# Forget gate in four column tiles, two more expert weights in spare room, and the last scatter in halves

### What is the reference?

```python
proj = jnp.einsum('bsd,dc->bsc', h, w_in)
z_pool, z_sg, z_conv, q, k, v, f_logit, gate_cols = jnp.split(proj, COL_SPLITS, axis=-1)   # f_logit: 4 columns
...
log_f = jax.nn.log_sigmoid((f_logit + b_f).astype(jnp.float32))
cum = jnp.cumsum(log_f, axis=1)                      # cum_k is its transpose
logits = jnp.einsum('bqhd,bkhd->bhqk', q_blk, k32) * scale
logits = logits + c_blk[..., None] - cum_k[:, :, None, :]
...
# mixture of experts; gc holds the routing gates, zero for experts a token doesn't use
a = jnp.einsum('td,edf->tef', tc, w1)
b = jnp.einsum('td,edf->tef', tc, w3)
hid = jax.nn.silu(a) * b * gc[:, :, None]
routed = jnp.einsum('tef,efd->td', hid, w2)
shared = jnp.einsum('tf,fd->td', jax.nn.silu(t @ sw1) * (t @ sw3), sw2)
x = x + gate_f * (routed + shared)
out = rms_norm(x, final_norm_g)
```

### What was edited?

The forget gate's weight block gets 32 columns per k-block (4 used, 28 zero). Its eight products go to four groups of 32 partitions, two products accumulated in each; ScalarE copies the result, and one matmul with a 0/1 matrix sums the four groups, placed between the two halves of unit 3. The spare tile is one slot wider, for w2 of the same expert of pair 7; w2 of the pair's other expert goes, half each, to two regions that the routing has finished with. The ring skips those loads. To make room, `give`, `pos` and `hidT_s` move to constants and other tiles not used any more. The semaphore `y_split` becomes one for each half, and the last scatter waits for each half by itself.

```diff
+        f_tiles = sig[:, 0, 0:T]
-        give = sb("give", [P, 2, P])
+        give = const[:, C_AT["mask"]:C_AT["mask"] + 2 * P].rearrange("p (r t) -> p r t", r=2)
-        spare = sb("spare", [P, 2, UNIT])
+        spare = sb("spare", [P, 3, UNIT])
+        pos = const[:, C_AT["upper"]:C_AT["upper"] + P].rearrange("p (b e) -> p b e", b=TB)
-        hidT_s = cm(TB, 2, P)
+        hidT_s = x_sb[:, 0, 0:4 * P].rearrange("p (b j t) -> p b j t", b=TB, j=2)
+        spare_half = [gate_m, flat2]
...
     # SyncE, the loads
-                    sp.wait_ge(w2_used[r], use)
-                    for e in range(2):
-                        load_2(r, e, it)
+                    if not (spared and r == SPARE_PAIR % 2):
+                        sp.wait_ge(w2_used[r], use)
+                        for e in range(2):
+                            load_2(r, e, it)
...
                         sp.dma_start(spare[:, w, :], w13_src[w][2 * SPARE_PAIR]).then_inc(spare_landed, 16)
+                    sp.dma_start(spare[:, 2, :], w2_src[2 * SPARE_PAIR]).then_inc(spare_landed, 16)
...
+            for j in range(2):
+                sp.wait_ge(*[(S["picked_done"], TB), (S["pair_gates"], 1)][j])
+                sp.dma_start(spare_half[j], w2_src[2 * SPARE_PAIR + 1][:, j * D:(j + 1) * D]).then_inc(spare_landed, 16)
             with sp.Fori(1, SPARE_PAIR // 2) as it:
...
     # ScalarE
             read_unit(2)
+            act.wait_ge(S["f_half"], 1)
+            act.activation(f_tiles[:, :], bank[7][:, 0:T], ACT.Copy).then_inc(S["f_tiled"], 1)
...
             act.wait_ge(S["sh_T"], 1)
+            act.wait_ge(S["x2_top"], 1)
...
     # VectorE
-            dve.tensor_scalar(fz[:, 0, :], bank[7][0:HEADS, 0:T], par[0:HEADS, P_AT["b_f"]:P_AT["b_f"] + 1], None,
+            dve.tensor_scalar(fz[:, 0, :], bank[7][0:HEADS, T:2 * T], par[0:HEADS, P_AT["b_f"]:P_AT["b_f"] + 1], None,
                               ALU.add).then_inc(S["f_read"], 1)
...
-                        dve.tensor_tensor(y_out[:, cols], bank[B_Y[hf]][:, :], gate_f[:, cols], ALU.mult).then_inc(S["y_split"], 1)
+                        dve.tensor_tensor(y_out[:, cols], bank[B_Y[hf]][:, :], gate_f[:, cols], ALU.mult)\
+                           .then_inc(S["y_high" if hf else "y_low"], 1)
...
     # TensorE
+            def forget_sum():
+                pe.wait_ge(S["f_tiled"], 1)
+                mm(bank[7][0:HEADS, T:2 * T], cn("fold_f"), f_tiles[:, :]).then_inc(S["f_done"], 1)
...
                 for m in range(2):
+                    if m and between:
+                        between()
...
             for k in range(KD):
-                ins = mm(bank[7][0:HEADS, 0:T], wf[:, k, :], hT[:, k, :], k == 0, k == KD - 1)
-            ins.then_inc(S["f_done"], 1)
-            channels(3, ("mix", 3))
+                ins = mm(bank[7][32 * (k % 4):32 * (k % 4) + 32, 0:T], wf[:, k, :], hT[:, k, :], k < 4, k >= 4)
+            ins.then_inc(S["f_half"], 1)
+            channels(3, ("mix", 3), forget_sum)
...
                     if spared:
-                        pe.wait_ge(spare_landed, 32)
+                        pe.wait_ge(spare_landed, 80)
...
                     if not first:
-                        pe.wait_ge(S["y_split"], 2 * n)
+                        pe.wait_ge(S["y_low"], n)
+                        pe.wait_ge(S["y_high"], n)
...
-                    pe.wait_ge(w2_landed[r], (step + 1) * 32)
+                    pe.wait_ge(w2_landed[r], step * 32 + (0 if late else 32))
...
-                                ins = mm(bank[B_Y[hf]][side, :], turned[:, r, j, side],
-                                         ring[:, 6 * r + 4 + q % 2, j * D + hf * 512:j * D + (hf + 1) * 512], j == 0, j == 1)
+                                w2 = ring[:, 6 * r + 4 + q % 2, j * D:(j + 1) * D]
+                                if spared:
+                                    w2 = spare_half[j] if q % 2 else spare[:, 2, j * D:(j + 1) * D]
+                                ins = mm(bank[B_Y[hf]][side, :], turned[:, r, j, side], w2[:, hf * 512:(hf + 1) * 512], j == 0, j == 1)
...
-            last = passes * (2 * PAIRS)
             pe.wait_ge(S["give_read"], passes * PAIRS)
-            pe.wait_ge(S["y_split"], last)
             for hf in range(2):
+                pe.wait_ge(S["y_high" if hf else "y_low"], passes * PAIRS)
                 scatter(1, hf, stop=True).then_inc(S["sum_done"], 1)
```

More of the change, by code:

```diff
@@ L88 @@
 CONST = {"ident": 128, "upper": 128, "strict": 128, "ones": 256,
-         "fold": 64, "inv": 512, "iota": CAP, "thr": 3, "mask": 384}
+         "fold": 64, "fold_f": HEADS, "inv": 512, "iota": CAP, "thr": 3, "mask": 384}
 C_AT, C_W = {}, 0
@@ L101 @@
     P_W += _w
-MISC = {"wf": KD * HEADS, "sg_w": HEADS * P, "pool_w": 2 * P, "sg_g": BW, "sg_beta": BW, "sg_bias": 2 * T}
+MISC = {"wf": KD * 32, "sg_w": HEADS * P, "pool_w": 2 * P, "sg_g": BW, "sg_beta": BW, "sg_bias": 2 * T}
 M_AT, M_W = {}, 0
@@ L161, in mi @@
             return misc[:, M_AT[name]:M_AT[name] + MISC[name]].rearrange(pattern, **kw)
-        wf = mi("wf", "p (k h) -> p k h", h=HEADS)
+        wf = mi("wf", "p (k h) -> p k h", h=32)
         sgw = mi("sg_w", "p (h t) -> p h t", h=HEADS)
@@ L256, in decoder_layer @@
         score, sel, gt, eq = cr(TB, E), cr(TB, E), cr(TB, E), cr(TB, E)
-        pre, picked, pos, gates = cr(TB, E), cr(TB, E), cr(TB, E), cr(TB, E)
+        pre, picked, gates = cr(TB, E), cr(TB, E), cr(TB, E)
         cm = carver(gate_m, D)
@@ L283, in decoder_layer @@
             final_in c_sig c_rep x_sq x_var x_rstd xn_done xT_done ada_done ada_read col_done acc_step ac_done h_done
-            unit_done f_done f_read exp_f cum_done cum_rows  conv_done
+            unit_done f_half f_tiled f_done f_read exp_f cum_done cum_rows  conv_done
             q_done k_done tv_done sigv_done v_var v_rstd vn_done tu_done sigu_done
@@ L292, in decoder_layer @@
             take_built pair_gates gate_mm slot_gated gathered gath_read first_read sig1_done th_done hid_done turn_done turn_read
-            sw2_gated give_read y0_done y_split pos_next sum_done x3_sq x3_var x3_rstd fin_done stored""".split()
+            sw2_gated x2_top give_read y0_done y_low y_high pos_next sum_done x3_sq x3_var x3_rstd fin_done stored""".split()
         S = {n: sem(n) for n in names}
@@ L1150, in begin_unit, with channels @@
                 return bank[B_UNIT[i % 2]], unit(u).rearrange("p (k n) -> p k n", k=KD)
-            def channels(i, u):
+            def forget_sum():
+                pe.wait_ge(S["f_tiled"], 1)
+                mm(bank[7][0:HEADS, T:2 * T], cn("fold_f"), f_tiles[:, :]).then_inc(S["f_done"], 1)
+            def channels(i, u, between=None):
                 b, w = begin_unit(i, u)
                 for m in range(2):
+                    if m and between:
+                        between()
                     for k in range(KD):
@@ L1432, in body @@
                                 side = slice(CAP * q, CAP * (q + 1))
-                                ins = mm(bank[B_Y[hf]][side, :], turned[:, r, j, side],
-                                         ring[:, 6 * r + 4 + q % 2, j * D + hf * 512:j * D + (hf + 1) * 512], j == 0, j == 1)
+                                w2 = ring[:, 6 * r + 4 + q % 2, j * D:(j + 1) * D]
+                                if spared:
+                                    w2 = spare_half[j] if q % 2 else spare[:, 2, j * D:(j + 1) * D]
+                                ins = mm(bank[B_Y[hf]][side, :], turned[:, r, j, side], w2[:, hf * 512:(hf + 1) * 512], j == 0, j == 1)
                         ins.then_inc(w2_used[r] if hf else S["y0_done"], 1)
-            spare_w = spare[:, :, :].rearrange("p w (k f) -> p w k f", k=KD)
+            spare_w = spare[:, 0:2, :].rearrange("p w (k f) -> p w k f", k=KD)
             for use in range(SPLIT):
@@ L1447, in _ @@
                 tb, hf = k // 2, k % 2
-                mm(bank[B_OUT[k]][:, :], ident, x_sb[:, tb, hf * 512:(hf + 1) * 512], False, False)
+                ins = mm(bank[B_OUT[k]][:, :], ident, x_sb[:, tb, hf * 512:(hf + 1) * 512], False, False)
+                if k == 0:
+                    ins.then_inc(S["x2_top"], 1)
             pe.wait_ge(S["sw2_gated"], 2)
@@ L1483, in constants @@
     c["iota"][:] = np.arange(CAP)
+    c["fold_f"][:] = i % 32 == np.arange(HEADS)
     c["fold"][:] = i % E == np.arange(E)
@@ L1498, in lay_out @@
     par = np.concatenate(cols + [b_f], 1)
-    wf = inp["w_in"][0][:, COL["f"]:COL["f"] + HEADS].reshape(KD, P, HEADS).transpose(1, 0, 2).reshape(P, KD * HEADS)
+    wf = inp["w_in"][0][:, COL["f"]:COL["f"] + HEADS].reshape(KD, P, HEADS).transpose(1, 0, 2)
+    wf = np.pad(wf, ((0, 0), (0, 0), (0, 32 - HEADS))).reshape(P, KD * 32)
     sg_w = inp["sg_w"][0].transpose(2, 0, 1).reshape(P, HEADS * P)
```

### Where does the old version spend its time?

One profiled execution on the slowest core, in us unless ns is written; L12 is line 12 of the kernel. 1 busy time (PEld: TensorE's weight loads), 2 busy tenths in 40 slices (PEclk: granted clock), 3 DMA queues, 4 the chain that ended last, 5 costly groups with the idle time before them and its releaser, 6 DMA issues.

```text
span 781.5 us, 12179 instructions
## 1 busy us (share of the span) xinstructions
PE 749.1 (96%) x5000; PEld 386.0 (49%) x5000; DVE 284.5 (36%) x750; ACT 133.9 (17%) x280; POOL 8.6 (1%) x22
## 2 busy tenths in 40 slices
PE   4799999999999998999999999999999999998995
PEld 2478888888886454333333333333333333333332
DVE  1108584764556486212223122220222212212214
ACT  3213230200000332112111121110111112111112
POOL 0200001000000000000000000000000000000000
PEclk9999999999999999999999999999999999999998
DMA  9999535886959584999999999999999999999981
GB/s 339 378 348 364 186 108 192 265 268 217 307 192 419 210 332 155 421 423 421 419 419 420 420 421 421 421 421 396 403 421 421 421 420 421 421 421 421 422 337 55
DMA packets 73425, 271.31 MB, mean 347 GB/s; under 512 B 4424, under 2 KB 33232, under 8 KB 48416
## 3 DMA queue, kind: packets, MB, share of 16 engines
q1 hardware_dynamic: 71664, 264.26, 86.1%
q0 software_dynamic: 1408, 6.20, 2.2%
q10 hardware_dynamic: 304, 0.13, 0.1%
HBM read 269.51 MB, written 1.05 MB: 346 GB/s over the span
## 4 chain that ended last, share of the span: by engine, by line
PE 83%; DMA 11%; DVE 2%; SPq 2%; ACT 1%; issue 1%; DVEq 0%; ACTq 0%
PE bank L1104 81%; DMA ring<-exp_w_dram 8%; DMA ring<-ada_w_dram 2%; SPq L359 1%; PE bank L1422 1%; DMA reg<-reg 1%; SPq L362 1%; DVE h_hT L1095 0%; DVE reg L945 0%; PE bank L1177 0%; ACT L587 0%; ACT h_hT L612 0%; ACT h_hT L473 0%; PE bank L1289 0%; DVE top L929 0%
## 5 line engine op out<-in xcount | busy, mean ns | idle before, releaser
L1104 PE MATMUL bank<-ring,h_hT 128*32 128x512 f32 (+2 forms) x2112 | 255.3, 586 | 5.6 <-DMA ring<-exp_w_dram 4.8
L1104 PEld LDWEIGHTS bank<-ring,h_hT 128*32 128x32 f32 (+1 forms) x2112 | 83.7, 114 | 161.7 <-issue 148.2
L1104 PE MATMUL bank<-h_hT,ring 128*128 128x256 f32 x704 | 157.1, 383 | 1.8 <-ACT h_hT L473 1.8
L1104 PEld LDWEIGHTS bank<-h_hT,ring 128*128 128x128 f32 x704 | 134.7, 192 | 20.9 <-ACT h_hT L473 2.0
L1104 PE MATMUL bank<-ring,const_misc 128*32 128x512 f32 x1024 | 116.5, 595 | 0.3
L1039 DVE TENSOR_TENSOR reg<-reg,bank 128x256 f32<-128x256 f32 x32 | 13.5, 421 | 220.6 <-ACT reg L627 220.6
L1063 DVE TENSOR_TENSOR y_out<-bank,reg 128x512 f32<-128x512 f32 x64 | 44.2, 691 | 86.9 <-PE bank L1104 86.9
L627 ACT ACTIVATE reg<-bank 128x256 f32<-128x256 f32 x32 | 12.3, 384 | 329.6 <-PE bank L1104 329.6
L1104 PE MATMUL bank<-y_out,give 64*128 64x512 f32 x256 | 63.6, 615 | 0.8 <-DVE y_out L1063 0.8
L1104 PEld LDWEIGHTS bank<-ring,const_misc 128*32 128x32 f32 x1024 | 30.2, 110 | 64.1 <-issue 58.4
L1104 PE MATMUL bank<-take,h_part 128*128 128x256 f32 x288 | 50.2, 298 | 0.4 <-ACT h_hT L612 0.2
(11 more groups left out here) (226 smaller groups left out, 388.4 us busy)
## 6 DMA issues: line engine op xcount, KB each, us to landing
ring<-exp_w_dram SPq DMA_DIRECT2D x190, 1024.0 KB, 13.8
ring<-ada_w_dram SPq DMA_DIRECT2D x24, 1024.0 KB, 12.3
ring<-w_in_dram SPq DMA_DIRECT2D x24, 1024.0 KB, 12.4
ring<-w_branch_dram SPq DMA_DIRECT2D x4, 1024.0 KB, 12.9
ring<-w_out_dram SPq DMA_DIRECT2D x4, 1024.0 KB, 8.1
ring<-shared_w_dram SPq DMA_DIRECT2D x2, 1024.0 KB, 13.8
spare<-exp_w_dram SPq DMA_DIRECT2D x2, 1024.0 KB, 16.2
reg<-ada_bp_dram POOLq DMA_DIRECT2D x3, 512.0 KB, 8.4
```

What stands on the lines that cost most here:

```text
L1104: return pe.matmul(o, lhsT, rhs, start=start, stop=stop, skip_group_check=True)
```

### What were the times without the change?

| what | value |
|---|---|
| time, median of 3 runs | 784.32 us (782.82 to 784.68) |
| the profiled execution's own time | 783.69 us |
| its span in the profile | 781.5 us |
| PE (TensorE matmul) busy | 749.1 us (96%) |
| DVE (VectorE) busy | 284.5 us (36%) |
| ACT (ScalarE) busy | 133.9 us (17%) |
| read from memory | 269.51 MB, 346 GB/s over the span |
| chain that ended last | PE 83%, DMA 11% |
| granted TensorE clock, mean | 0.995 |

### Faster or slower?

Change in run time: -0.48%.

| | before | after |
|---|---|---|
| median, 5 runs each, same chip | 784.06 us (782.82 to 784.68) | 779.84 us (777.91 to 780.36) |
| the profiled execution's own time | 783.69 us | 780.33 us |
| its span | 781.5 us | 778.0 us |

The ratio is 0.9952, with a 95% interval of 0.9934 to 0.9971: 3.8 us faster, 2.3 to 5.2. A later set of 11 runs of the changed kernel gave 0.9954 (0.9937 to 0.9970).

A forecast was written before the change was run, and what follows sets the result against it. The prediction took TensorE as the limit where the change acts first. It summed 1.0 (gate less wider block) + 0.3 (tail) + 0.7 (last scatter) = 2.0 us gained, so 782.3 us, range 780.0 to 784.2 us.

The forecast's parts named there:

- The dry stretch swallows the lead: Expert stream: 2 MB less (5.0 us) only makes it idle sooner near 545 us, slots full; the late waits stay.
- The tail at the restart, 0.3 us: Expert stream near 545 us: 0.3 us gained for the tail of transfers that was still running.
- The forget gate, 1.2 us: Gate to logits: TensorE has 2.25 us less to do, but row transfers leave only 1.2 us earlier; 1.2 us gained.
- TensorE would then wait about 1.4 us: Logits: TensorE's wait for the gate's two row transfers grows from 0.31 to about 1.4 us.
- The forecast's way to a slower time: Row transfers beside saturated weight loads land 3.5 us later, attention on VectorE slips: 785.5 us; slower by over 0.3%, chance 0.07.
- The wider weight block, 0.2 us: Forget gate's weight block: its greater width costs 0.2 us, taken off the gate's 1.2 us.
- The last scatter, 0.7 us: End of kernel: the scatter's first half no longer waits for VectorE's second half of 0.70 us; 0.7 us saved.

### Why was the prediction near in its mechanisms and short in its size?

The kernel went from 784.06 to 779.84 us, ratio 0.9952 (0.9934 to 0.9971). The main cause is the forget gate: from its first matmul to the logits the traces show 1.7 us less (1.6 to 1.8 by the pair of traces taken), about half of it from row transfers that leave earlier and half from one that lands sooner. After it comes the last scatter, with 0.9 us. The spare room for w2 of pair 7, the largest part of the edit, brings 0.1 us in the traces. The forecast was 782.3 us with a range of 780.0 to 784.2. The measured median of 779.84 lies 0.16 us below the low end; the ratio applied to the 784.32 us that the forecast started from gives 780.6, just inside it. The gain was forecast at 2.0 us and measured at 3.8.

**The dry stretch swallows the lead: right, and it decides the case.** The prediction said that leaving 2 MB (5.0 us of transfers) out of the stream at pair 7 only makes the stream go idle sooner, as all slots are full near 545 us while TensorE works on the shared expert. With the w2 loads of pair 7 put back into the stream the kernel took 780.70 us against 780.48. With the same room filled by w2 of pair 23, behind the dry stretch, it took 775.84 us, and the seven late pairs (from 24 to 31) 99.12 us in place of 103.5. TensorE needs about 14.1 us for a pair (99.12 less 0.3 of waiting, over seven); the stream, when it is the limit, brings one every 14.9 us (pairs 28 and 29 of the changed kernel started 14.92 and 14.98 us after the one before). The stream loses 0.8 us of its lead in each pair, and gets it back when TensorE has other work or when a load is left out, but never above full slots. The prediction named only the stretch near 545 us; the lead was capped already near 392 us, where the share of the transfers fell to 0.00 for 2 us. The Trainium skill, page "DMA: Bandwidth & Descriptors", section "Anatomy of one DMA — SWDGE (gpsimd) path", says that DMA engines do not wait on semaphores, and that such a wait happens on the issuing sequencer before dispatch. The trace agrees: SyncE had waited 16.1 us for TensorE when it issued its next loads at 545.41 us, and the engines' share was 0.08 from 545 to 546 us.

**The tail at the restart, 0.3 us: too small to be seen.** The forecast gave this much for transfers still running when the stream restarts. The seven late pairs took 103.52 us with the room and 103.60 without it. Runs of the two kernels with the same mean granted clock lie 0.5 to 0.6 us apart, with two or three of each, which the scatter of single runs does not tell from 0.1.

**The forget gate, 1.2 us: the mis-sized term, 1.7 us measured.** That TensorE would not keep all of what it saves (2.25 us forecast, 3.62 - 1.07 - 0.59 = 2.0 measured) was right. The sizes: the sixteen instructions fell from 3.62 to 1.07 us (0.9 forecast), the summing matmul took 0.59 (0.45 forecast), and the gate's chain on VectorE and ScalarE again took 4.57 us. The gate was thus ready 1.6 us later (1.4 forecast), and the two small transfers that carry its rows to the logits left 0.9 us earlier after the gate's first matmul (1.2 forecast). All these go against the gain. What outweighed them is the landing of the second row transfer. The step "TensorE would then wait about 1.4 us" failed: it waited 0.51 us. The forecast had kept the transfer's time of 5.80 us from issue to landing without a reason, and it came out at 5.05: 0.9 from leaving earlier and 0.75 from landing sooner make the 1.6 us of this pair of traces. The forecast's way to a slower time, a landing 3.5 us later, did not come. In every trace with the new gate that transfer took 5.03 to 5.06 us, in every trace with the old one 5.75 to 5.93. With the old gate put back alone, the way from the gate to the logits took 18.07 us again, against 16.31 and 16.32. And the gain is kept: from the logits to the transposed hidden values of pair 24 it took 589.0 us in both traces of the changed kernel, and 589.1 and 589.3 before. Why the transfer lands sooner at its new moment no run settles. The Trainium skill, page "DMA: Bandwidth & Descriptors", section "Issuing engines are not separate DMA queues", says that transfers from different issuing engines run on the same 16 engines and interleave; a transfer whose time depends on the moment would fit that. But the mean share of those engines was 1.07 during the 5.80 us and 1.08 during the 5.05 us, so the load as such does not tell the two apart, and no run tests it. For the matmuls themselves, the Trainium skill's page "TensorEngine Tiling (Array Packing)", section "Key Properties", says that tiles operate independently; the trace agrees, with a factor of 3.62 / 1.07 = 3.4 for four tiles.

**The wider weight block, 0.2 us against: not seen.** The forecast took this off for the larger load. The first unit of the mixers started at 32.05 and 32.66 us in the two traces with the narrow block, and at 32.16 to 32.40 in the six with the wide one.

**The last scatter, 0.7 us: 0.9 us.** The first half of the scatter no longer waits for VectorE's second half, and the forecast counted that half's 0.70 us. TensorE's wait had been 0.81 us, and from the transposed values of the last pair to the scatter's start the traces show 0.9 us less. The version with the old gate and without the room, which keeps only this part and the moved tiles, ran at a ratio of 0.9984 (0.9973 to 0.9995).

**What stays open.** The parts make 1.7 + 0.9 + 0.1 = 2.7 us. The two sets of runs of the whole change give 3.8 and 3.6 us, with intervals that reach down to 2.3 and 2.4. So up to 1 us is not placed by the ratios. Part of it is the clock of the runs that were compared: on one chip, at a mean granted clock of 0.997, the spans are 778.6 to 779.0 us before (three runs) and 775.8 to 776.1 after (three), and at 0.993 the median is 781.3 before (ten) and 778.2 after (two). That is 3.0 and 3.1 us, 0.3 to 0.4 more than the parts. The late pairs may hold it. The first pair of traces had 105.19 against 103.48 us there, and the second trace of the kernel before 103.91, so most of that was one odd landing. But the four traces with the old gate took 103.71 to 105.19 us there, and the three with the new gate and no load left out behind the dry stretch 103.48 to 103.60. So 0.2 us or more in the late pairs may go with the new gate, and why is not shown.

### What carries over to other kernels?

A load taken out of a saturated stream pays only if no stretch with full buffers lies between it and the wait that it is to shorten: look in the windows for the last place where the transfers run dry, and leave out loads behind it. When a shorter operation feeds a chain through other engines, follow its result to the next join on the critical engine; here the gate itself became ready later and the join still came earlier. And before a stage difference between two traces is explained, profile the same kernel twice.

### What did the runs show of the hardware?

The clock at the start of the mixers differs between executions, and moves more time than any part of the change. The windows from 32 to 40 us, of the changed kernel, of the kernel before in its second trace, and of the version that holds w2 of pair 23 in the room:

```profile
32.00:40.00 8.00, 7.63 (x25) 6.37 (x26) 0.23 (x1) 1.60 (x2) 2.20 (x5) 0.70 1.05 386
```

```profile
32.00:40.00 8.00, 7.34 (x27) 6.20 (x28) 0.53 (x2) 1.89 (x3) 2.69 (x6) 0.79 1.05 385
```

```profile
32.00:40.00 8.00, 7.70 (x36) 6.79 (x37) 0.17 (x1) 2.02 (x3) 2.33 (x6) 1.00 1.05 387
```

The granted clock (the column before the DMA share) was 0.67 to 0.70 in four traces, 0.79 in the two of the kernel before, and 1.00 in two. It is a mean over 8 us, so for part of them TensorE ran at the lower of its two levels, 1.2 GHz instead of 2.4. Ahead of this stretch it had stood idle for about half of the time or more, waiting for weights and for the other engines (busy for 1.56 to 2.16 of the 4 us from 28 to 32 us), and the moment of the fall differed: from 28 to 32 us the mean was 1.00 in the first trace of the kernel before and 0.76 in the first of the changed one. From 40 to 765 us it was 1.00 in all eight. The three units ahead of the gate took 20.92 us at 1.00, 22.45 and 22.61 at 0.79, and 23.13 to 23.32 at 0.70 to 0.67: 2.4 us between the ends. So the first pair of traces hid half a microsecond of the gain here (22.61 before, 23.13 after), and two traces should be compared stage by stage. Which kernel meets which clock in a given run is not settled by eight traces.
